# Reordering VectorE and ScalarE in two feed-forwards' up part, and weighing a modulation matrix on VectorE

**Trace summary.** How to read it: one execution, slowest core, us unless ns; L and a number is a source line. 1 busy time by engine, 2 the same in 40 slices (tenths; PEclk the granted TensorE clock), 3 DMA queues, 4 the chain that set the end, 5 groups by cost and what they waited for, 6 DMA issues and landing times. The chain is left out here.

```text
span 3539.8 us, 56253 instructions
## 1 busy us (share of the span) xinstructions
PE 3276.4 (93%) x22604; PEld 2718.0 (77%) x22604; DVE 2003.6 (57%) x3154; ACT 1215.9 (34%) x2048; POOL 890.2 (25%) x502
## 2 busy tenths in 40 slices
PE   8999999988999988999899899978888979999999
PEld 7888888867887767777788777758776768888887
DVE  5852656523876457777778535134333355555685
ACT  3112222122665134444345420234332143333443
POOL 2333333345111422222200144222221322222000
PEclk9999999999999989999999899979998989999999
DMA  4354334333002324444374264310010313333742
GB/s 128 134 183 126 120 108 124 115 113 122 9 9 72 122 66 140 147 137 160 125 270 121 85 186 110 111 71 21 21 39 2 125 60 100 114 100 95 265 134 93
DMA packets 355295, 387.95 MB, mean 110 GB/s; under 512 B 27328, under 2 KB 258291, under 8 KB 353835
## 3 DMA queue, kind: packets, MB, share of 16 engines
q1 hardware_dynamic: 325214, 295.50, 27.4%
q10 hardware_dynamic: 28864, 86.66, 6.5%
q0 software_dynamic: 960, 2.21, 0.3%
HBM read 271.98 MB, written 112.33 MB: 109 GB/s over the span
## 5 line engine op out<-in xcount | busy, mean ns | idle before, releaser
L951 PE MATMUL bk<-ffn_bhi,ffn_ahi 128*128 128x512 f32 x1240 | 492.5, 401 | 68.5 <-ACT ffn_u L1161 32.2
L951 PE MATMUL bk<-ffn_blo,ffn_ahi 128*128 128x512 f32 x1240 | 487.0, 397 | 0.0
L951 PE MATMUL bk<-ffn_bhi,ffn_alo 128*128 128x512 f32 x1240 | 486.8, 397 | 0.0
L914 POOL TENSOR_TENSOR ffn_alo<-ffn_raw,ffn_ahi 128x512 fp32r<-128x512 f32 x134 | 219.7, 1650 | 724.1 <-ACT ffn_ahi L1092 724.1
L211 PE MATMUL acc<-h_hi,whi 128*128 128x512 f32 x1136 | 374.4, 409 | 29.7 <-POOL wlo L171 10.9
L211 PE MATMUL acc<-h_lo,whi 128*128 128x512 f32 x1136 | 359.9, 396 | 0.0
L211 PE MATMUL acc<-h_hi,wlo 128*128 128x512 f32 x1136 | 358.2, 395 | 0.0
L194 POOL TENSOR_TENSOR whi<-raw,ones 128x1024 fp32r<-128x1024 f32 (+1 forms) x83 | 156.5, 1886 | 769.5 <-PE acc L211 564.8
L951 PEld LDWEIGHTS bk<-ffn_bhi,ffn_ahi 128*128 128x128 f32 x1240 | 238.6, 193 | 128.1 <-issue 74.2
L951 PEld LDWEIGHTS bk<-ffn_bhi,ffn_alo 128*128 128x128 f32 x1240 | 238.4, 192 | 51.0
L951 PEld LDWEIGHTS bk<-ffn_blo,ffn_ahi 128*128 128x128 f32 x1240 | 239.4, 193 | 49.3
(11 more groups left out here) (603 smaller groups left out, 6485.2 us busy)
## 6 DMA issues: line engine op xcount, KB each, us to landing
ffn_graw<-ffn_gated SPq DMA_DIRECT2D x154, 256.0 KB, 2.7
raw<-w_in SPq DMA_DIRECT2D x51, 512.0 KB, 4.0
projT<-proj_stage ACTq DMA_DIRECT2D x51, 512.0 KB, 3.0
ffn_ada_raw<-w_ada SPq DMA_DIRECT2D x12, 2048.0 KB, 9.0
ffn_raw<-w_up SPq DMA_DIRECT2D x44, 512.0 KB, 6.8
ffn_gated<-ffn_gout SPq DMA_DIRECT2D x44, 512.0 KB, 3.3
ffn_gated<-ffn_gt SPq DMA_DIRECT2D x22, 768.0 KB, 6.3
ffn_drow<-w_down SPq DMA_DIRECT2D x44, 256.0 KB, 5.6
```

Of the source, the lines that this page charges most:

```text
L914: nc.gpsimd.tensor_tensor(a_lo[:, slot], source, a_hi[:, slot], ALU.subtract).then_inc(s[f"low{slot}"], 1)
L951: ins = nc.tensor.matmul(o, wt[:, w, k, :], xt[:, x, k, :], start=first and i == 0, stop=last and i == 2, skip_group_check=reopened)
```

**Timings so far.**

- Time, median of 3 (lowest, highest): 3535.69 us (3531.47, 3542.2)
- Profiled execution, its own time: 3541.95 us
- Its span: 3539.8 us
- PE, DVE, ACT busy, share of the span: 93%, 57%, 34%
- First up part, products of line 951: 1284.2 to 1787.1 us
- Second up part, products of line 951: 2860.9 to 3301.4 us
- PE busy in 1390 to 1490, clock: 88.75 us, 0.95
- PE busy in 2960 to 3060, clock: 100.00 us, 1.00
- DVE, ACT busy in 1390 to 1490: 76.56 us, 42.17 us

**Task.**

```python
def conv_ffn(h, w_up, conv_w, conv_b, w_down):          # first block, D_FF = 2816
    a, b = jnp.split(h @ w_up, 2, axis=-1)
    a_pad = jnp.pad(a, ((0, 0), (CONV_W - 1, 0), (0, 0)))
    ac = conv_b + sum(conv_w[i] * a_pad[:, i:i + S] for i in range(CONV_W))
    return (jax.nn.gelu(ac) * b) @ w_down

# second block, D_FF_2 = 2816
c_act = jax.nn.silu(c)
ada = c_act @ w_ada + b_ada                              # w_ada is 1024 x 6144
sh_m, sc_m, g_m, sh_f, sc_f, g_f = jnp.split(ada, 6, axis=-1)
...
h = modulate(rms_norm(x), sh_f, sc_f)
ffn = (jax.nn.silu(h @ ffn_w_gate) * (h @ ffn_w_up)) @ ffn_w_down
```

**Modification.** ScalarE copies `u2` before it activates the pair before, and no longer scales the modulation chunks. VectorE moves `gate_out` behind the making of the next pair's sums, `low_s1_s2` behind `read_c11`, `make_s3` behind `read_c22`, and `gated_sums` behind `make_s3`. `weigh` is now a chain of eight operations that multiply a slice by its `c_act` column and add it to the running tile, each waiting for the one before, in place of three additions over slices that ScalarE had scaled. The reordering acts in both feed-forwards, the weighing in the first only.

```diff
@@ block.scalar
-            def scale_modulation(p, first):
-                if p not in ada_chunks:
-                    return
-                act.wait_ge(s["ada_in"], 16 * (ada_chunks[p] + 1))
-                act.wait_ge(s["c_done"], 1)
-                for k in range(first, first + 2):
-                    nc.scalar.activation(ada_raw[:, k, :], ada_raw[:, k, :], ACT.Copy, scale=c_act[:, k:k + 1]).then_inc(s["ada_scaled"], 1)
...
                     high_s4(p)
+                    copy_u2(p)
                     activate(p - 1)
-                    copy_u2(p)
-                    scale_modulation(p, 0)
                     if p < LAST:
                         high_sums(p + 1)
                         high_12(p + 1)
...
                     copy_u3(p)
-                    scale_modulation(p, 2)
                 if p < LAST:
                     high_s3(p + 1)
-                    scale_modulation(p, 4)
                     copy_s1(p + 1)
-                    scale_modulation(p, 6)
@@ block.vector
             def weigh(c):
-                ada = Steps(dve, s["ada_step"], 2 * c)
+                ada = Steps(dve, s["ada_step"], c * (KD - 1))
                 dve.wait_ge(s["ada_in"], 16 * (c + 1))
-                if c > 0:
+                if c == 0:
+                    dve.wait_ge(s["c_done"], 1)
+                else:
                     dve.wait_ge(s["ada_summed"], c)
-                dve.wait_ge(s["ada_scaled"], KD * (c + 1))
-                ada.link(tt(ada_raw[:, 0:4, :], ada_raw[:, 0:4, :], ada_raw[:, 4:8, :], ALU.add))
-                ada.link(tt(ada_raw[:, 0:2, :], ada_raw[:, 0:2, :], ada_raw[:, 2:4, :], ALU.add))
-                tt(ada_part[:], ada_raw[:, 0, :], ada_raw[:, 1, :], ALU.add).then_inc(s["ada_done"], 1)
+                for k in range(KD):
+                    if k == 0:
+                        last = nc.vector.tensor_scalar(ada_part[:], ada_raw[:, 0, :], c_act[:, 0:1], None, ALU.mult)
+                    else:
+                        last = nc.vector.scalar_tensor_tensor(out=ada_part[:], in0=ada_raw[:, k, :], scalar=c_act[:, k:k + 1],
+                                                              in1=ada_part[:], op0=ALU.mult, op1=ALU.add)
+                    if k < KD - 1:
+                        ada.link(last)
+                last.then_inc(s["ada_done"], 1)
...
                     read_c12(p - 1)
                     convolve(p - 1)
                     low_s4(p)
-                    gate_out(p - 1)
-                    if p % 2 == 0:
-                        gated_sums(p - 1)
                 if p - 2 in ada_chunks:
                     take(ada_chunks[p - 2])
                 if p < LAST:
                     make_s1_s2_s4(p + 1)
-                    low_s1_s2(p + 1)
+                if p >= 2:
+                    gate_out(p - 1)
                 read_c11(p)
                 if p < LAST:
-                    make_s3(p + 1)
+                    low_s1_s2(p + 1)
                 else:
                     low_step(0)
                     low_step(1)
                 read_c22(p)
+                if p < LAST:
+                    make_s3(p + 1)
+                if p % 2 == 0:
+                    gated_sums(p - 1)
                 if p < LAST:
                     low_s3(p + 1)
```

More of the change, by code:

```diff
@@ L795, in feed_forward @@
     if w_ada is not None:
-        names += "ada_scaled ada_in ada_step ada_done ada_summed ada_taken c_done "
+        names += "ada_in ada_step ada_done ada_summed ada_taken c_done "
     with phase(nc, names, [(f"bk{i}", [P, NH, HALF], F32) for i in range(4)]) as (block, s, ps):
```

**Predicted.** The prediction took TensorE to bound both up parts. Removing 38.9 us of waits and about 8 us of slow matmuls, less 10 to 12 us of new waits, gave 35 us less: 3500 us, 8 times in 10 between 3483 and 3522.

**Effect.** Slower: a run takes 0.56% more time than it did.

The changed kernel takes 3557.47 us (median of 6 runs, 3549.71 to 3564.78); the kernel before, timed beside it, 3536.54 us. The ratio is 1.0056, with a 95% interval of 1.0039 to 1.0074: slower by about 21 us. The profiled execution took 3559.76 us, its span is 3558.0 us.

The account below looks back on a forecast made before the run.

Parts of the forecast that it names:

- The second up part: Second up part, 440.7 us: nothing waits in it, so nothing is won; its lists have slack enough for the new order.
- The 32.2 us of waits for u2: First up part: TensorE's twelve waits for the copy of u2, 32.2 us, go once the copy precedes the activation.
- About 10 us of new wait, at the read of c22: The read of c22, for which P3 waits, comes later: about 1 us in half the pairs, some 10 us in all.
- A chunk's weighing: On VectorE: seven multiply-adds and a shorter first one take about 5.6 us, against 4.25 us for three undisturbed additions.
- The rival: First up part: multiply-adds stretch to 1420 ns, a chunk takes 11 us, VectorE paces; about 3555 us; slower by over 0.3%: 0.05.
- About 8 us won from matmuls that run slower behind a wait: TensorE: about 8 us won from slow matmuls behind the 38.9 us of waits for u2 and u3.
- The sum: Whole kernel: 38.9 us of waits plus about 8 us of slow matmuls, less 10 to 12 us new waits: 35 us less.

**Why the prediction was wrong.**

It said 3500 us, between 3483 and 3522, with 0.88 on faster; the kernel took 3557.47 us, slower by 0.56%.

**The main cause** is a consequence that the predicted sum did not hold. VectorE's gate and its sums for the down part moved to later places in a pair. A store waits for them in SyncE's list, and the next load of weights stands behind that store. ScalarE then waited 216.2 us for weights in the two up parts together (41.9 before), up to 13.2 us at a time, with the copy of u2 and the activation behind it in its list. With nothing but the load issued ahead of the store, the changed kernel fell from 3557.47 to 3521.43 us: 36 us, more than the whole loss of 21. In the kernel before, the same swap changed nothing (3533.62 against 3538.04 us, ratio 0.9991, interval 0.998 to 1.0003): the order of the load and the store costs only where the sums are late. With only the sums put back directly behind the gate the changed kernel took 3539.99 us, and ScalarE still waited 121.7 us for weights. The sums wait for the gate, which the change also moved to later; its share was not measured by itself. The Trainium skill, page "TensorE: Matmul & The Clock Gate", section "Architectural detail: the array is 16× 32×32, not 1× 128×128", says that ScalarE's and VectorE's queues are strictly first in, first out. By that rule one late input holds up all that follows, and the trace agrees: the copy of u2 ran at 3105.46, straight after the split that had waited 11.56 us for its weights, and TensorE stood until 3106.18.

**The second up part: nothing waits there, so nothing is won, and its lists have slack enough for the new order.** This step failed, and by the most: the part grew from 441.2 to 464.1 us, more than the whole loss of the profiled span. The slack was judged on VectorE's and ScalarE's lists and not on SyncE's. With the load first the part took 438.6 us, so of those two lists it was true.

**The 32.2 us of waits for u2 are gone once the copy stands ahead of the activation.** Half right. With the load first no wait for u2 was left in either part. But 23.0 us of waits for the gate took its place in the first part: product P1 of the next pair, which comes one product of 2.7 us after P7 (twelve matmuls, 442 or 443 of which ran in each 100 us without gaps), needs the bank that the gate reads, and the gate stands behind the same convolution and activation. That wait was in the code, in `p1`, and the prediction counted only the waits for u2, u3 and c22. Nor could the copy be moved by itself: in the kernel before, that swap alone made 3571.9 us, 35 slower; its waits point to VectorE's list, which still had the gate ahead of the next pair's sums. The turns of the two engines are one change.

**About 10 us of new wait, at the read of c22.** Misplaced and mis-sized: at c22 nothing new came (one wait of 3.2 us in the first part, where the kernel before had one of 4.3), and at the gate 24.0 us did (23.0 with the load first). These hang on the weighing. With half of its eight operations left out, and the load first, they were gone, and the first part fell from 485.3 to 448.2 us.

**A chunk's weighing takes about 5.6 us on VectorE, against 4.25 for the three additions.** The first figure was nearly right. The timeline of the kernel after, where nothing disturbs a chunk:

```profile
1674.19 0.49 DVE L1408 TENSOR_SCALAR ffn_ada_part<-ffn_ada_raw,ffn_ada_c 128x512 f32<-128x512 f32 x1 [2.05 <-PE bk L1032]
1674.72 5.47 DVE L1410 SCALAR_TENSOR_TENSOR ffn_ada_part<-ffn_ada_raw,ffn_ada_c,ffn_ada_part 128x512 f32<-128x512 f32 x7
```

That is 6.0 us. But 4.25 us is the additions' best case (the shortest chunk took 4.27): over the twelve chunks they were busy 69.5 us, 5.8 each, and the new chain 74.7 us, 6.2 each, so VectorE's load barely grew. The rival, that the multiply-adds stretch to 1420 ns and VectorE paces the part, was the right side for the wrong reason: they averaged 820 ns, and the weighing alone, put into the kernel before, gave 3540.94 us (ratio 1.0009, interval 0.9996 to 1.0022).

**About 8 us won from matmuls that run slower behind a wait.** The first part of the kernel before had 456.2 us of busy matmuls, against 440.4 for the same matmuls with the load first and half of the weighing left out, where few gaps are left: 15.8 us to win. But with the load first the busy time was 454.2 us, so only 2.1 came back, as new gaps stood where old ones had gone.

**The sum.** The expected gain was 35 us. Without the held-up queue the change gave 15.8 (3521.43 against 3537.2). The first part's terms, from one profiled execution of each: 38.1 us of waits for u2 and u3 went (38.9 expected), 1.1 went at c22, 23.0 came at the gate (10 to 12 expected), and 2.1 us of slow matmuls came back (8 expected). That makes 18.3 us, and the part went from 503.5 to 485.3 us. So the rest of the miss is the wait at the gate, and the slow matmuls that it left.

**What to carry to other kernels.**

When work moves later in one engine's list, look up who waits for it, and above all which DMA issue does: in an in-order list of issues, a store that waits also delays every load written behind it. For each product of TensorE write down all the waits that stand ahead of it and not only the one that the profile names, since the one that ends last hides those that would have ended just before. And a swap on one engine can be a loss until the other engine's order follows.

**What the runs showed of the hardware.**

A gap in TensorE's work can cost more than its length. With the load first, leaving out half of the weighing took 23.2 us of idle time from TensorE's first up part and 13.8 us of busy time from the same 1956 or 1957 matmuls, the mean granted clock going from 0.96 to 0.98 of full speed, 2.4 GHz. It is not in proportion to the idle time, though: from the kernel before to the changed one with the load first, idle time fell by 15.9 us (47.8 to 31.9) and busy time by only 2.1, with a mean clock of 0.96 in both.

Short stretches in which the clock falls to its lower level, 1.2 GHz, go with the extra time. Of the 32 windows of 12 us from 1344 to 1728, seven have a mean granted clock below 1.00 with the load first, and none once half of the weighing is left out. One such stretch, in the kernel before:

```profile
1596.95 0.47 PE L951 MATMUL bk<-ffn_bhi,ffn_ahi 128*128 128x512 f32 x1 [2.76 <-ACT ffn_u L1161]
1597.26 0.39 PE L951 MATMUL bk<-ffn_blo,ffn_ahi 128*128 128x512 f32 x1
...
1598.43 0.63 PE L951 MATMUL bk<-ffn_bhi,ffn_ahi 128*128 128x512 f32 x1
1598.86 0.63 PE L951 MATMUL bk<-ffn_blo,ffn_ahi 128*128 128x512 f32 x1
...
1601.83 0.39 PE L951 MATMUL bk<-ffn_bhi,ffn_alo 128*128 128x512 f32 x1
```

TensorE had stood for 2.76 us and run again for 1.5 us when eight matmuls in a row started 0.43 us apart, against 0.23 us before and after: about 1.6 us lost on top of the wait. The window from 1596 to 1608 us has a mean granted clock of 0.86, the one before it 1.00. Not every gap has such a stretch behind it: in the same kernel waits of 2.03 and 1.48 us end at 1391.07 and 1398.24, and the granted clock from 1392 to 1404 is 1.00.
